# A two-layer decoder step: the order of the last projection's tiles, its weights' places and its residual loads

## The chip, the cores and the metric

The kernel runs on all 8 cores of one Trainium2 chip. Each core works on its own rows and there is no exchange between them. The metric is the device time in microseconds of the slowest core, from one launch.

A core has five engines with an instruction stream each: TensorE (PE, matmuls), VectorE (DVE), ScalarE (ACT), GpSimd (POOL) and SyncE (SP). They wait for each other on semaphores alone, and SyncE, ScalarE and GpSimd can issue DMA transfers.

## The reference

The reference is one inference step of a model of width 2048: a layer of gated linear attention, then a layer of sliding-window softmax attention, each with a residual add, and a final RMSNorm:

```
h1 = x  + gla(x) @ w_out_a
o  = sink_attention(q, k, v) * silu(z)          # of rmsnorm(h1)
h2 = h1 + o @ w_out_b                           # the last projection
y  = h2 * rsqrt(mean(h2 * h2) + 1e-6) * g_final # over 2048 columns
```

There are 4 prompts of 2048 tokens and 32 samples of 8 new tokens. A core computes 1024 prompt rows and 32 sample rows of y; beside y it gives recurrent states and key/value windows, which this change does not touch.

## The kernel before

**Tiles.** A core's rows of the second layer are 9 tiles: tiles 0 to 7 of 128 rows, tile 8 of the 32 sample rows (`HS`). The last projection multiplies `ozT` (the gated attention output, transposed, bf16, 16 slices of 128) with `w_out_b`, in 4 blocks of 512 output columns. The texts count the blocks 1 to 4, the code `blk` 0 to 3. A full tile of a block is 16 matmuls of 128x512 (`project`, lines 346 and 347), the 32-row tile 64 small ones (`quarters`, line 353).

**What stands ahead.** The attention goes in four groups of heads, nine tiles each: scores (`SC2`), their exponentials on ScalarE (`EX`), the tables' product on VectorE (`PM`), values and sums (`PV`), and the normed and gated result into `ozT` (`OZ`). Block 1 of the last projection is woven into the fourth group, two tiles behind it. Blocks 2, 3 and 4 follow, each over its nine tiles, block by block; TensorE's order is the Python loop at the end of `tensor`. The results go to PSUM banks 2 to 5 in turn.

**Weights.** All weights of 512 columns pass through two buffers, `wbuf[0]` and `wbuf[1]`, in the order of the list `WL`. GpSimd loads each in two halves (line 1538; a cast from float32 to bf16 on the way) as soon as the entry two places earlier has been used: block 3 after block 1's last matmul, block 4 after block 2's.

**Residual.** h1 was written to DRAM (`h1s`). SyncE loads it in pieces of 128x512 float32 into three buffers in turn, `hpa` for block 1 and `hpb` for blocks 2 to 4 (line 1676), each after VectorE has used the piece three places earlier. VectorE adds the piece to the PSUM bank and writes h2 (`H2A`; all of VectorE's tensor_tensor are recorded at line 1136). h2, 9 tiles of 2048 columns in float32, lies over regions that the attention used.

**Norm and store.** ScalarE squares and sums each h2 piece (`SQ3`, line 802). When block 3 is through, VectorE adds up the three partial sums of all tiles at once (`ss3b`, lines 1517 and 1519). For each tile of block 4 ScalarE then makes the scale in two small functions (Ln and Exp), and VectorE multiplies the tile's 2048 columns with the scale and `gfin` in one operation (`Y`, line 1139), one tile behind the adds. GpSimd stores each tile of y, 1 MB, when its `Y` is done (lines 1587 and 1589), and waits for the last to land. `gfin` is loaded by SyncE at line 1671.

Of the kernel before, what the change touches and what calls it, by code (L numbers as in the profile page):

```python
# [12 lines left out]
D = 2048  # L13
# [94 lines left out]
def build_program():  # L108
# [27 lines left out]
    with ExitStack() as st:  # L136
# [119 lines left out]
        hpa = [A.at(H2 + 55296 + 2048 * i, [128, 512], F32) for i in range(3)]  # L256
        hpb = [A.at(R2 + 14592 + 2048 * i, [128, 512], F32) for i in range(3)]
# [12 lines left out]
        HS = [(i, 32 if i == 8 else 128) for i in range(9)]  # L270
        PCHUNKS = [(0, 512), (512, 384)]
# [23 lines left out]
        WN = {name: n for n, (name, _, _) in enumerate(WL)}  # L295

# [30 lines left out]
        def tensor(e):  # L327
# [435 lines left out]
            def OB(blk, s, T):  # L763
                if s == 0:
                    e.wait_ge(*at(f"w{WN['ob', blk] % 2}", "ob", blk))
                if blk == 0:
                    e.wait_ge(*at("oz", 3, s))
                b = pick("ob" if blk else "proj", "ob", blk, s)
                if T == 32:
                    quarters(b, ozT, s * 128, wtile("ob", blk), 0, 16).then_inc(*done("ob", blk, s))  # L770
                else:
                    project(b, ozT, s * 128, T, wtile("ob", blk), 0, 512, "ob", blk, s)
                freed[b] = ("h2", blk, s)
# [21 lines left out]
            for blk in range(1, 4):  # L795
                for s, T in HS:
                    OB(blk, s, T)


        def scalar(e):  # L800
# [322 lines left out]
            for blk in range(1, 4):  # L1123
                for s, T in HS:
                    SQ3(blk, s, T)
                    if blk == 3:
                        e.wait_ge(*at("ss3b"))
                        e.wait_ge(*at("ss3", 3, s))
                        act(rs3[:T, s:s + 1], ss3[:T, s, 3:4], AF.Ln, scale=1.0 / D, bias=ss3b[:T, s:s + 1]).then_inc(*done("rs3l", s))
                        e.wait_ge(*at("rs3l", s))  # L1130
                        act(rs3[:T, s:s + 1], rs3[:T, s:s + 1], AF.Exp, scale=-0.5).then_inc(*done("rs3", s))


        def vector(e):
# [210 lines left out]
            for blk in range(4):  # L1345
                for slot, T in MS:
# [6 lines left out]
                    e.wait_ge(*at(f"xpc{m % 6}", blk, slot))  # L1353
# [158 lines left out]
            for blk in range(1, 3):  # L1512
                for s, T in HS:
                    H2A(blk, s, T)
            H2A(3, *HS[0])
            e.wait_ge(*at("ss3", 2, 8))
            e.reduce_sum(out=ss3b[:], in_=ss3[:, :, 0:3], axis=AX.X).then_inc(*done("ss3s"))
            e.wait_ge(*at("ss3s"))
            e.tensor_scalar(out=ss3b[:], in0=ss3b[:], scalar1=1.0 / D, scalar2=EPS, op0=ALU.mult, op1=ALU.add).then_inc(*done("ss3b"))
            e.wait_ge(*at("gfin"))  # L1520
            for s, T in HS[1:]:
                H2A(3, s, T)
                Y(*HS[s - 1])
            Y(*HS[8])


        def gpsimd(e):
# [54 lines left out]
            for blk in range(4):  # L1582
                wload(("ob", blk))
            for slot, T in HS:
# [5 lines left out]
            e.wait_ge(*at("yout", 8))  # L1590


        def sync(e):
# [15 lines left out]
            for h in range(4):  # L1609
# [18 lines left out]
            for blk in range(4):  # L1628
                for slot, T in MS:
# [7 lines left out]
                    if m >= 2:  # L1637
                        e.dma_start(out=xpc[m % 6][:T, :], in_=xrows(slot)[:, 512 * blk:512 * (blk + 1)]).then_inc(*dma(f"xpc{m % 6}", blk, slot))
# [27 lines left out]

            e.wait_ge(*at("qu", 3, 2, 3))
            for blk in range(4):
                if blk == 1:
                    e.wait_ge(*at("pvd", 3, 8))  # L1670
                    e.dma_start(out=gfin[:], in_=gfin_d).then_inc(*dma("gfin"))
                for s, T in HS:
                    m = blk * 9 + s
                    if m >= 3:
                        e.wait_ge(*at("h2", *divmod(m - 3, 9)))
                    e.dma_start(out=(hpb if blk else hpa)[m % 3][:T, :], in_=h1s[s * 128:s * 128 + T, 512 * blk:512 * (blk + 1)]).then_inc(*dma(f"hpc{m % 3}", blk, s))
# [137 lines left out]
```

## Time and profile before

| | us |
|---|---|
| median of 3 timed runs (lowest, highest) | 1270.13 (1269.12, 1271.28) |
| the profiled execution's own time | 1268.42 |
| its span on the slowest core, core 4 | 1266.9 |
| spans of the other cores | 1262.2 to 1265.9 |
| TensorE busy | 1207.3 (95%) |
| VectorE busy | 580.1 (46%) |
| ScalarE busy | 561.2 (44%) |
| GpSimd busy | 96.2 (8%) |

The profiled execution is one run; its span goes from the first to the last instruction of a core, and its own time is 1.5 us longer. All stretches and starts below are microseconds from the start of the span, of core 4 where no other is named. A busy TensorE is read from matmul records whose ends are modelled, so consecutive records overlap a little.

### The profile page before, as it was taken

The numbers are of one execution on the slowest core, as the hardware profiler recorded it, in microseconds if no ns is written. First come the engines' busy times: TensorE is split into PE (matmuls) and PEld (weight loads), VectorE is DVE, ScalarE is ACT, GpSimd is POOL, SyncE is SP. The second block draws the span as 40 slices with busy tenths as digits, with TensorE's granted clock in tenths as the row PEclk, the third lists the DMA queues.
The fourth block names the chain that finished last, engine by engine and source line by source line (L and its number), as shares of the span: only waits on it lengthen the run. The fifth ranks groups of instructions, "written<-read, shape, count | busy, mean of one in ns | idle before, by whom it ended". The sixth has DMA issues, their size and how long they took to land.

```text
span 1266.9 us, 23676 instructions; the slowest of 8 cores (1262.2 to 1266.9 us)
## 1 busy us (share of the span) xinstructions
PE 1207.3 (95%) x8471; PEld 657.5 (52%) x8550; DVE 580.1 (46%) x975; ACT 561.2 (44%) x1147; POOL 96.2 (8%) x130
## 2 busy tenths in 40 slices
PE   2899999999999999999999999999999999999995
PEld 2565675554454455445544454556655555554442
DVE  4464443136413632461365555532255555666237
ACT  6465432336606541652364334421147374766222
POOL 0000010000100100010001111100000000000001
PEclk9999999999999999999999999999999999999998
DMA  9958585342944474476439998637544445445869
GB/s 254 197 128 175 120 114 109 46 59 73 174 68 67 109 140 67 68 183 77 72 73 220 194 202 183 136 55 131 82 56 82 67 67 94 68 65 128 153 136 301
DMA packets 110776, 151.89 MB, mean 120 GB/s; under 512 B 5448, under 2 KB 84872, under 8 KB 108440
## 3 DMA queue, kind: packets, MB, share of 16 engines
q0 software_dynamic: 84016, 88.65, 45.9%
q1 hardware_dynamic: 26360, 61.60, 16.5%
q8 instruction: 72, 1.18, 0.4%
q14 instruction: 40, 0.33, 0.1%
q10 hardware_dynamic: 288, 0.14, 0.0%
HBM read 193.58 MB, written 29.10 MB: 176 GB/s over the span
## 4 chain that ended last, share of the span: by engine, by line
PE 92%; DMA 3%; issue 2%; ACT 2%; DVE 1%; DVEq 0%; SPq 0%; POOL 0%; ACTq 0%; POOLq 0%
PE ps L346 29%; PE ps L707 17%; PE ps L522 10%; PE ps L651 7%; PE ps L409 4%; PE ps L441 3%; PE ps L453 2%; PE ps L359 2%; PE ps L347 2%; PE ps L671 2%; DMA sb_wbuf<-w_in_a 2%; PE ps L747 1%; ACT arena L802 1%; PE ps L720 1%; PE ps L539 1%
## 5 line engine op out<-in xcount | busy, mean ns | idle before, releaser
L1136 DVE TENSOR_TENSOR arena<-ps,arena 128x512 f32<-128x512 f32 (+8 forms) x344 | 194.7, 569 | 447.8 <-PE ps L523 151.1
L802 ACT ACTIVATE arena<-arena 128x512 bf16<-128x512 f32 (+9 forms) x363 | 265.1, 751 | 272.9 <-DVE arena L1136 204.8
L346 PE MATMUL ps<-sb_wbuf,arena 128*128 128x512 bf16 x1658 | 381.1, 379 | 4.0 <-issue 1.9
L802 ACT ACTIVATE arena<-ps 128x512 bf16<-128x512 f32 (+9 forms) x343 | 176.3, 553 | 331.4 <-PE ps L347 98.6
L346 PEld LDWEIGHTS ps<-sb_wbuf,arena 128*128 128x128 bf16 (+1 forms) x1710 | 163.3, 98 | 196.1 <-issue 7.3
L707 PE MATMUL ps<-arena,sb_wbuf 128*128 128x384 bf16 (+1 forms) x1440 | 231.7, 314 | 0.0
L707 PEld LDWEIGHTS ps<-arena,sb_wbuf 128*128 128x128 bf16 x1440 | 139.0, 98 | 83.9 <-issue 13.5
L522 PE MATMUL ps<-arena,sb_wbuf 128*128 128x384 bf16 (+1 forms) x720 | 128.1, 330 | 0.0
L1136 DVE TENSOR_TENSOR arena<-ps,sb_gvec 128x512 bf16<-128x512 bf16 (+4 forms) x142 | 104.8, 777 | 49.0 <-PE ps L360 32.3
L1136 DVE TENSOR_TENSOR arena<-arena 128x1024 bf16<-128x1024 bf16 (+3 forms) x120 | 72.9, 614 | 58.9 <-ACT arena L802 54.3
L651 PE MATMUL ps<-sb_wbuf,arena 128*128 128x512 bf16 x416 | 97.0, 379 | 1.1 <-issue 0.2
L522 PEld LDWEIGHTS ps<-arena,sb_wbuf 128*128 128x128 bf16 x720 | 69.5, 98 | 47.3
L359 PE MATMUL ps<-sb_ident,arena 128*128 128x128 bf16 (+1 forms) x520 | 49.9, 230 | 29.1 <-DVE arena L1151 16.2
L1139 DVE SCALAR_TENSOR_TENSOR arena<-arena,ps 128x512 f32<-128x512 f32 x96 | 67.3, 743 | 15.5 <-PE ps L539 14.8
L359 PEld LDWEIGHTS ps<-sb_ident,arena 128*128 128x128 bf16 (+1 forms) x520 | 38.1, 104 | 51.4 <-issue 38.1
L651 PEld LDWEIGHTS ps<-sb_wbuf,arena 128*128 128x128 bf16 x432 | 40.5, 98 | 43.4 <-issue 0.8
L1538 POOL DMA_DIRECT2D sb_wbuf<-w_in_a x32 | 28.0, 886 | 415.1 <-PE ps L353 288.1
L409 PE MATMUL ps<-arena,sb_wbuf 128*128 128x384 bf16 (+1 forms) x251 | 50.2, 360 | 2.8 <-DMA sb_wbuf<-w_in_a 2.2
L441 PE MATMUL ps<-arena 128*128 128x256 bf16 x448 | 50.5, 275 | 0.2 <-DVE arena L1136 0.2
L441 PEld LDWEIGHTS ps<-arena 128*128 128x128 bf16 x448 | 43.9, 99 | 6.1 <-issue 0.6
L802 ACT ACTIVATE arena<-ps,sb_es 128x128 f32<-128x128 f32 (+1 forms) x144 | 40.3, 384 | 12.5 <-PE ps L757 12.0
L347 PE MATMUL ps<-sb_wbuf,arena 128*128 128x512 bf16 (+1 forms) x113 | 42.8, 379 | 0.1
(119 smaller groups left out, 848.7 us busy)
## 6 DMA issues: line engine op xcount, KB each, us to landing
sb_wbuf<-w_in_a POOLq DMA_DIRECT2D x26, 1024.0 KB, 17.6
arena<-xw SPq DMA_DIRECT2D x16, 1024.0 KB, 10.9
sb_wbuf<-w_in_b POOLq DMA_DIRECT2D x16, 1024.0 KB, 15.8
arena<-xw SPq DMA_DIRECT2D x36, 256.0 KB, 7.3
sb_wbuf<-w_in_a POOLq DMA_DIRECT2D x16, 512.0 KB, 21.7
arena<-st_in SPq DMA_DIRECT2D x16, 512.0 KB, 14.1
ssamp<-arena SPq DMA_DIRECT2D x16, 512.0 KB, 3.4
sb_wbuf<-w_out_a POOLq DMA_DIRECT2D x8, 1024.0 KB, 18.2
```

What stands on the lines that cost most here:

```text
L346: e.matmul(psum[b][:T, 0:nco], lhsT=xTt[:, k, c0:c0 + T], rhs=wt[:, k, wc:wc + nco], start=k == 0, stop=False)
L347: e.matmul(psum[b][:T, 0:nco], lhsT=xTt[:, 15, c0:c0 + T], rhs=wt[:, 15, wc:wc + nco], start=False, stop=True).then_inc(*done(*key))
L359: e.transpose(out=pv[:, j, :], in_=src(j), identity=ident[:T, :T])
L409: mm = e.matmul(psum[b][:, 0:n], lhsT=wbuf[0][:, k, wc:wc + 128], rhs=xTp[:, k, c0:c0 + n], start=k == 0, stop=k == 15)
L441: mm = e.matmul(psum[b][:, j * 256:(j + 1) * 256], lhsT=xbp[t][:, c0:c0 + 128], rhs=kdnp[:, t, :], start=t == 0, stop=t == 6)
L522: e.matmul(psum[b][:, 0:n], lhsT=wt[:, k, wc:wc + 128], rhs=xT[:, k, c0:c0 + n], start=k == 0, stop=False)
L651: e.matmul(psum[b][:, :], lhsT=ogT[:, k, c0:c0 + T], rhs=wt[:, k, :], start=k == 0, stop=False)
L707: e.matmul(psum[b][:, 0:n], lhsT=wt[:, k, blk * 128:(blk + 1) * 128], rhs=hbT[:, k, c0:c0 + n], start=k == 0, stop=False)
L802: return e.activation(out=out, in_=in_, func=func, **kw)
L1136: return e.tensor_tensor(out=out, in0=in0, in1=in1, op=op)
L1139: return e.scalar_tensor_tensor(out=out, in0=in0, scalar=scalar, in1=in1, op0=op0, op1=op1)
L1538: e.dma_start(out=wb[:, kh * 8:(kh + 1) * 8, off:off + nco], in_=src[:, kh * 8:(kh + 1) * 8, :]).then_inc(*dma(f"w{n % 2}", *name, *(() if ...
```

## The change

Nothing of what is computed changes. The parts:

- **Order.** Blocks 1 and 2 stay. Then come (3, tile 0), (3, tile 1), (4, tile 0), (4, tile 1), and from there blocks 3 and 4 alternate tile by tile, with the tiles in the order 2, 3, 8, 4, 5, 6, 7. TensorE, ScalarE and VectorE follow the one list `BS`.
- **Weights.** Block 3 gets a third place, `wob`, in the region that the attention's keys and tables used. GpSimd asks for it when the attention's last sums are done, and for block 4, into `wbuf[1]`, when block 1's last matmul is done.
- **h1.** `hpa` and `hpb` are gone. SyncE loads h1 straight to the place of h2, and the add reads and writes it there. Block 1's nine pieces are asked for when the third group's attention is done, block 2's nine when the fourth group's queries are; blocks 3 and 4 come as one piece of 1024 columns for each tile, three directly behind block 2's and six after block 4's weights have landed. The pieces count on ten semaphores by threes (`H1G`); an add waits for the last piece of its group.
- **Norm.** The partial sums are added up for each tile ahead of its last add (`SSB`). `Y` of a tile comes after the next tile's add of block 3.
- **Last tile.** Tile 7's first 1024 columns are multiplied with `gfin` on VectorE before its last add and with the scale on ScalarE after it; the other 1024 go through VectorE as before. ScalarE stores the first half itself, SyncE the second, 512 KB each. The other eight tiles are still stored by GpSimd.

The diff, cut to its core:

```diff
-        hpa = [A.at(H2 + 55296 + 2048 * i, [128, 512], F32) for i in range(3)]
-        hpb = [A.at(R2 + 14592 + 2048 * i, [128, 512], F32) for i in range(3)]
+        wob = A.at(R3, [128, 16, 512], BF16)
...
+        BT = (0, 1, 2, 3, 8, 4, 5, 6, 7)
+        BS = [(0, s) for s in range(9)] + [(1, s) for s in range(9)] + [(2, 0), (2, 1), (3, 0), (3, 1)] + [(b, s) for s in BT[2:] for b in (2, 3)]
+        H1G = ((0, 0, 0, 1, 1, 1, 2, 2, 2), (3, 3, 3, 4, 4, 4, 5, 5, 5), (6, 6, 6, 7, 8, 8, 9, 9, 7))
+        H1L = (2, 5, 8, 2, 5, 8, 2, 8, 5, 7)
...
+        OBW = [(wbuf[1], "w1"), (wbuf[0], "w0"), (wob, "wob"), (wbuf[1], "w1")]
...
 (tensor)
-            for blk in range(1, 4):
-                for s, T in HS:
-                    OB(blk, s, T)
+            for blk, s in BS[9:]:
+                OB(blk, *HS[s])
...
 (scalar)
+            for blk, s in BS[9:]:
+                T = HS[s][1]
+                SQ3(blk, s, T)
+                if blk == 3:
+                    e.wait_ge(*at("ss3b", s))
...
+            e.wait_ge(*at("rs3", 7))
+            e.wait_ge(*at("y", "hg"))
+            act(h2[:, 0:2, 7, :], h2[:, 0:2, 7, :], AF.Copy, scale=rs3[:, 7:8]).then_inc(*done("ya"))
+            e.wait_ge(*at("ya"))
+            e.dma_start(out=y_o[896:1024, 0:1024].rearrange("p (a b) -> p a b", b=512), in_=h2[:, 0:2, 7, :]).then_inc(*dma("yla"))
+            e.wait_ge(*at("yla"))
...
 (vector, H2A)
-                    tt(h2[:, blk, s, :], psum[b][:, :], hp[:, :], ALU.add).then_inc(*done("h2", blk, s))
+                    tt(h2[:, blk, s, :], psum[b][:, :], h2[:, blk, s, :], ALU.add).then_inc(*done("h2", blk, s))
...
+            def SSB(s, T):
+                e.wait_ge(*at("ss3", 2, s))
+                e.reduce_sum(out=ss3b[:T, s:s + 1], in_=ss3[:T, s, 0:3], axis=AX.X).then_inc(*done("ss3s", s))
+                e.wait_ge(*at("ss3s", s))
+                e.tensor_scalar(out=ss3b[:T, s:s + 1], in0=ss3b[:T, s:s + 1], scalar1=1.0 / D, scalar2=EPS, op0=ALU.mult, op1=ALU.add).then_inc(*done("ss3b", s))
+
+            for s, T in HS:
+                H2A(1, s, T)
             e.wait_ge(*at("gfin"))
+            todo = []
+            for blk, s in BS[18:]:
+                if blk == 2:
+                    H2A(2, *HS[s])
+                    for t in todo:
+                        Y(*HS[t])
+                    todo = []
+                    if s == 7:
+                        e.wait_ge(*at("ss3", 1, 7))
+                        tt(h2[:, 0:2, 7, :], h2[:, 0:2, 7, :], gfin[:, 0:1024].rearrange("p (a b) -> p a b", b=512), ALU.mult).then_inc(*done("y", "hg"))
+                else:
+                    SSB(*HS[s])
+                    H2A(3, *HS[s])
+                    todo.append(s)
+            e.wait_ge(*at("rs3", 7))
+            stt(h2[:, 2:4, 7, :], h2[:, 2:4, 7, :], rs3[:, 7:8], gfin[:, 1024:2048].rearrange("p (a b) -> p a b", b=512),
+                ALU.mult, ALU.mult).then_inc(*done("y", 7))
...
 (gpsimd)
-            for blk in range(4):
-                wload(("ob", blk))
-            for slot, T in HS:
+            wload(("ob", 0))
+            wload(("ob", 1))
+            for blk in (2, 3):
+                if blk == 2:
+                    e.wait_ge(*at("pvd", 3, 8))
+                    e.wait_ge(*at("qe", 3, 2, 3))
+                else:
+                    e.wait_ge(*at("ob", 0, 8))
+                src = w_out_b[:, 512 * blk:512 * (blk + 1)].rearrange("(k p) n -> p k n", p=128)
+                for kh in range(2):
+                    e.dma_start(out=OBW[blk][0][:, kh * 8:(kh + 1) * 8, :], in_=src[:, kh * 8:(kh + 1) * 8, :]).then_inc(
+                        *dma(OBW[blk][1], "ob", blk, *(() if kh else (0,))))
+            for slot in BT[:8]:
...
-            e.wait_ge(*at("yout", 8))
+            e.wait_ge(*at("yout", 6))
...
 (sync)
+            def h1in(blk, s, T):
+                n = 2 if blk == 2 else 1
+                e.dma_start(out=h2[:T, blk:blk + n, s, :], in_=h1s[s * 128:s * 128 + T, 512 * blk:512 * (blk + n)].rearrange("p (a b) -> p a b", b=512)).then_inc(
+                    *dma(f"res{H1G[blk][s]}", "h1", blk, s))
+
+            e.wait_ge(*at("oz", 2, 8))
+            e.wait_ge(*at("sz", 3, 2))
+            for s, T in HS:
+                h1in(0, s, T)
             e.wait_ge(*at("qu", 3, 2, 3))
+            for s, T in HS:
+                h1in(1, s, T)
+            for s in BT[:3]:
+                h1in(2, *HS[s])
+            e.wait_ge(*at("pvd", 3, 8))
+            e.dma_start(out=gfin[:], in_=gfin_d).then_inc(*dma("gfin"))
+            e.wait_ge(*at("w1", "ob", 3))
+            for s in BT[3:]:
+                h1in(2, *HS[s])
+            e.wait_ge(*at("y", 7))
+            e.dma_start(out=y_o[896:1024, 1024:2048].rearrange("p (a b) -> p a b", b=512), in_=h2[:, 2:4, 7, :]).then_inc(*dma("ylb"))
+            e.wait_ge(*at("ylb"))
```

## Rows read from the trace of the kernel before

**Rows 1.** Spans by core, with the mean granted TensorE clock.

```profile
core 4: 1266.9 us, clock 0.991
```

**Rows 2.** The page, part 4: shares of the chain of waits.

```profile
PE 92%; DMA 3%; issue 2%; ACT 2%; DVE 1%; DVEq 0%; SPq 0%; POOL 0%; ACTq 0%; POOLq 0%
```

**Rows 3.** TensorE's timeline: start, us, line, operation, count, [idle before]; block starts and end.

```profile
1166.19 3.19 PE L346 MATMUL ps<-sb_wbuf,arena 128*128 128x512 bf16 x14 [0.16 <-issue]
...
1250.86 0.38 PE L347 MATMUL ps<-sb_wbuf,arena 128*128 128x512 bf16 x1
1251.17 1.08 PE L353 MATMUL ps<-sb_wbuf,arena 128*32 128x128 bf16 x64
```

**Rows 4.** VectorE's timeline at the end of the kernel.

```profile
1228.13 0.17 DVE L1519 TENSOR_SCALAR sb_ss3b<-sb_ss3b 128x9 f32<-128x9 f32 x1
...
1251.42 0.69 DVE L1136 TENSOR_TENSOR arena<-ps,arena 128x512 f32<-128x512 f32 x1 [0.50 <-PE ps L347]
1252.03 2.34 DVE L1139 SCALAR_TENSOR_TENSOR arena<-arena,sb_rs 128x2048 f32<-128x2048 f32 x1
1254.29 1.17 DVE L1136 TENSOR_TENSOR arena<-ps,arena 32x128 f32<-32x128 f32 x4
1255.38 4.59 DVE L1139 SCALAR_TENSOR_TENSOR arena<-arena,sb_rs 128x2048 f32<-128x2048 f32 x2
```

**Rows 5.** GpSimd's timeline: the stores of tiles 6 and 7.

```profile
1254.93 0.71 POOL L1587 DMA_DIRECT2D y<-arena  x1 [2.74 <-DVE arena L1139]
1258.27 0.71 POOL L1587 DMA_DIRECT2D y<-arena  x1 [2.63 <-DVE arena L1139]
```

**Rows 6.** Landing of y's stores issued at 1254.93, then at 1258.27.

```profile
DMA to landing us min/median/max: 7.1/7.1/7.1
...
DMA to landing us min/median/max: 5.6/5.6/5.6
```

**Rows 7.** Closing drains at line 1690; SyncE's last load before its drain.

```profile
L1690 POOLq DRAIN  x1: 1620/1620/1620, 1265.0 to 1265.0; - x1
L1690 SPq DRAIN  x1: 7/7/7, 1246.0 to 1246.0; - x1
...
1245.28 0.32 SPq L1676 DMA_DIRECT2D arena<-h1s  x1
```

**Rows 8.** Loads of h1 (duration ns, first and last start); waits for them from 1080 on.

```profile
L1676 SPq DMA_DIRECT2D arena<-h1s x36: 317/320/433, 1126.5 to 1245.3; - x36
...
DVE arena L1136 <- DMA arena<-h1s: 6.2, 2, 3.3
```

**Rows 9.** Landing of weight pairs: block 1 on core 4, block 3 on core 1.

```profile
DMA to landing us min/median/max: 11.2/13.8/16.4
...
DMA to landing us min/median/max: 16.3/20.3/24.4
```

**Rows 10.** ScalarE: timeline rows, groups by form; landing of the 512 KB stores `ssamp`.

```profile
16.89 0.20 ACT L802 ACTIVATE sb_rs<-sb_rs 128x1 f32<-128x1 f32 x1
17.19 2.00 ACT L802 ACTIVATE arena<-arena,sb_rs 128x2048 bf16<-128x2048 f32 x1
...
1253.46 0.20 ACT L802 ACTIVATE sb_rs<-sb_rs 128x1 f32<-128x1 f32 x1
...
L802 ACT ACTIVATE arena<-arena 128x1024 bf16<-128x1024 f32 x16 | 16.8, 1052 | 0.2
L802 ACT ACT_TABLE_LOAD x17 | 21.8, 1283 | 44.5 <-PE ps L720 27.5 <-DMA arena<-xw 10.7 <-DVE arena L1136 5.7
...
DMA to landing us min/median/max: 2.8/3.4/5.9
```

**Rows 11.** TensorE's timeline around its wait in the fourth group's attention.

```profile
1100.83 0.62 PE L747 MATMUL ps<-arena 128*64 128x512 bf16 x4 [2.23 <-DVE arena L1136]
...
1101.61 4.29 PE L707 MATMUL ps<-arena,sb_wbuf 128*128 128x384 bf16 x15
1105.91 2.60 PE L707 MATMUL ps<-arena,sb_wbuf 128*128 128x384 bf16 x15
```

More of the change, by code:

```diff
@@ L764, in OB @@
                 if s == 0:
[L765 removed]
+                    e.wait_ge(*at(OBW[blk][1], "ob", blk))
                 if blk == 0:
@@ L769, in OB @@
                 if T == 32:
-                    quarters(b, ozT, s * 128, wtile("ob", blk), 0, 16).then_inc(*done("ob", blk, s))
+                    quarters(b, ozT, s * 128, OBW[blk][0], 0, 16).then_inc(*done("ob", blk, s))
                 else:
-                    project(b, ozT, s * 128, T, wtile("ob", blk), 0, 512, "ob", blk, s)
+                    project(b, ozT, s * 128, T, OBW[blk][0], 0, 512, "ob", blk, s)
                 freed[b] = ("h2", blk, s)
@@ L1120, in scalar @@
             SQ3(0, *HS[8])
[L1123 to L1131, printed above, removed]
+            for blk, s in BS[9:]:
[3 more added lines that the diff above has]
+                    e.wait_ge(*at("ss3b", s))
+                    e.wait_ge(*at("ss3", 3, s))
+                    act(rs3[:T, s:s + 1], ss3[:T, s, 3:4], AF.Ln, scale=1.0 / D, bias=ss3b[:T, s:s + 1]).then_inc(*done("rs3l", s))
+                    e.wait_ge(*at("rs3l", s))
+                    act(rs3[:T, s:s + 1], rs3[:T, s:s + 1], AF.Exp, scale=-0.5).then_inc(*done("rs3", s))
+            e.wait_ge(*at("rs3", 7))
[4 more added lines that the diff above has]
+            e.wait_ge(*at("yla"))
         def vector(e):
@@ L1510, in Y @@
                     ALU.mult, ALU.mult).then_inc(*done("y", s))
[L1512 to L1519, printed above, removed]
-            e.wait_ge(*at("gfin"))
[L1521 to L1524, printed above, removed]
+            def SSB(s, T):
[5 more added lines that the diff above has]
+                H2A(1, s, T)
+            e.wait_ge(*at("gfin"))
+            todo = []
[15 more added lines that the diff above has]
+                ALU.mult, ALU.mult).then_inc(*done("y", 7))
         def gpsimd(e):
@@ L1616, in sync @@
                     for slot, T in MS[:2]:
-                        e.dma_start(out=xpc[slot][:T, :], in_=xrows(slot)[:, 0:512]).then_inc(*dma(f"xpc{slot}", 0, slot))
+                        e.dma_start(out=xpc[slot][:T, :], in_=xrows(slot)[:, 0:512]).then_inc(*dma(f"res{slot}", 0, slot))
                 for j in range(4):
@@ L1637, in sync @@
                     if m >= 2:
-                        e.dma_start(out=xpc[m % 6][:T, :], in_=xrows(slot)[:, 512 * blk:512 * (blk + 1)]).then_inc(*dma(f"xpc{m % 6}", blk, slot))
+                        e.dma_start(out=xpc[m % 6][:T, :], in_=xrows(slot)[:, 512 * blk:512 * (blk + 1)]).then_inc(*dma(f"res{m % 6}", blk, slot))
                     if 10 <= m < 14:
```

23 lines of the change are left out of this document (7 added, 16 removed).

## The prediction

> **What bounds the kernel now.** I read the spans by core first. Core 4 is the slowest at 1266.9 us, at a granted clock of 0.991 [rows 1], so the sum is made on it. The page's chain of waits then gives TensorE 92% and DMA 3% of the span [rows 2]: only time taken from TensorE's stream or from the stretch behind its last matmul counts.
>
> TensorE's own timeline of the last projection says which. Blocks 2 to 4 run with one gap of 0.16 us each (the row of 1166.19 stands again at 1194.93 and 1223.67, so a block is 28.74 us). The last full tile ends at 1250.86 + 0.38 = 1251.24, the 32-row tile at 1251.17 + 1.08 = 1252.25 [rows 3]. Call 1252.25 E. Nothing in this stretch waits for the weights or for h1. Behind E lie 1266.9 - 1252.25 = 14.65 us without a matmul. There is nothing to win before E and up to 14.65 us behind it.
>
> How the 14.65 us are made, by VectorE and the ends: the add of tile 7, block 4, starts 0.18 us after its matmul (1251.42); the normalization of tile 6 runs 2.34 us and the next operation starts 2.26 us after it did (1252.03, 1254.29); the adds of the 32-row tile follow, and then the two normalizations of tiles 7 and 8 in a row, 4.59 us [rows 4]. GpSimd issues the 1 MB store of tile 6 at 1254.93 and that of tile 7 at 1258.27 [rows 5]; they land after 7.1 and 5.6 us, at 1262.0 and 1263.9 [rows 6]. The store of tile 8 follows, and only when all have landed does GpSimd's closing drain start, at 1265.0; it takes 1.62 us, and 0.3 us later the span is over [rows 7]. So the tail is three full normalizations in a row on one engine, a software-issued store behind another, and a drain.
>
> **The change, part by part.** The PE stream has the same 27 tiles in blocks 2 to 4 and the same weight loads, so E stays; only the order differs, and the last tile is a full one (tile 7, block 4) in place of the 32-row one. The 32-row tile is stored some 28 us before the end.
>
> *h1 loads.* 36 paced loads of one piece each, 1126.5 to 1245.3 [rows 8], become 9 for block 1 (issued before 1126.5 now, when the third group's attention is done), 9 for block 2, and 9 double ones for blocks 3 and 4. SyncE issues 27 in place of 36. What is saved is VectorE's wait for them, 6.2 us in all [rows 8], which lay beside matmuls, so zero; if the cover were gone it would be the same 6.2 us at most. Against that a burst of 12 loads now leaves at 1126.5, the moment at which block 2's weights are asked for. By the longest landing of [rows 9], 24.4 us, those would be there near 1152; TensorE reads them from 1166.0 on, 14 us later, and the three double loads that are new in the burst are 1.5 MB, under 10 us at the pace that follows. I take zero.
>
> *Weights.* Block 3 now goes to its own place and is asked for when the attention is over, two tiles of block 1 (3.455 + 1.1 us) ahead of 1166.0, so near 1161.5; block 4 near 1166.5, when block 1 frees its buffer. Block 3 is read at 1194.93, block 4 at 1194.93 + 2 x 3.455 = 1201.8, where before it was 1223.67. GpSimd has four 1 MB loads in a row. With nothing beside them a pair landed after 11.2 and 16.4 us, so the second half came 16.4 - 11.2 + 0.9 (issue distance) = 6.1 us behind the first; on core 1, beside h1 loads and its neighbour, after 16.3 and 24.4, a pace of 9.0 us [rows 9]. Four halves then end at 1161.6 + 11.2 + 3 x 6.1 = 1191.1 or at 1161.6 + 16.3 + 27 = 1204.9. SyncE holds the remaining h1 loads back until block 4 has landed, so only gfin lies beside; I take 1194, 8 us early, cost zero. The h1 loads behind that wait are first used at 1194.93 + 7 x 3.455 = 1219.1, so they have 25 us.
>
> The Trainium skill ("DMA: Bandwidth & Descriptors", the Bandwidth section) puts HBM at some 358 GB/s for one core; a half reads 2.1 MB of float32, and 2.1 MB in the 6.1 us of the row is 344 GB/s, so the trace agrees, and by the rule four halves and gfin's 1 MB (9.4 MB) would take 26.4 us and land near 1190, which speaks for no stall.
>
> *The pairs.* In 6.91 us (two tiles) VectorE now does two adds of 0.69, two small operations of 0.17 and one normalization of 2.34 [rows 4]: 4.1 us, covered. ScalarE has two squares and two small functions: covered. Without this cover the small operations would cost 8 more pairs of 0.35 us, 2.8 us. Stores of 1 MB leave every 6.91 us and no longer every 3.45, so that of tile 6 has the engines to itself.
>
> *The end, counted from E.* VectorE: the add of (3, tile 7) starts at E - 3.45 + 0.18 = -3.27; 0.61 later (1251.42 to 1252.03) normalization of tile 6, -2.66 to its successor at -0.40. That successor is new: half of tile 7 times gfin, 128x1024 float32 from two SBUF operands, which no row has. Bounds: 0.6 (as a 128x512 add) and 2.26 (as the full normalization); I take half the full one plus a little, 1.15, as width sets both rows. Then two small operations, 0.28 from one to the next, and the last add starts at -0.40 + 1.15 + 0.28 + 0.17 = +1.2, where the matmul alone would allow +0.18: this edit costs 1.0 us on the path. From the start of the add to the end of the second small ScalarE function is 1253.46 + 0.20 - 1251.42 = 2.25 [rows 4, 10], so the scale is there at +3.45. Now the halves run side by side: VectorE's 1024 columns, 1.2 us, to about +4.7; ScalarE's copy of the other 1024, 1.05 [rows 10], to +4.55. Both engines' queues issue at +4.65 and +4.8: 512 KB each, hardware-issued. Bounds for the landing: 2.8 and 5.9 of the 16 stores of the same 512 KB, median 3.4 [rows 10]; a hardware-issued pair beside a 1 MB store is in no row, so above I keep 7.1 [rows 6]. Tile 6's store is issued at -0.32 + 0.56 = +0.2 and lands at 5.8 to 7.3, still flowing at +4.8. In the tail of before, stores queued behind each other landed 1.9 us apart per MB [rows 6]; the second half therefore adds some 0.9 to 3.4: I take 4.3, landing at +9.1. SyncE has seven settled waits and its drain behind: from 1245.28 + 0.32 to 1246.0, 0.4 us; then 0.3 to the end [rows 7]. The tail is 9.8 us. GpSimd's drain of 1.62 starts at +7.3 at the latest and is over by +8.9: it has left the path.
>
> Sum: 14.65 - 9.8 = 4.85 us. The profiled execution took 1268.42 (span 1266.9 and 1.5 around it), so 1263.6; it lies 1.7 below the median of the three timed runs, 1270.13, from which I forecast 1265.3.
>
> A rule of the Trainium skill speaks against splitting the last store ("DMA: Bandwidth & Descriptors", "Issuing engines are not separate DMA queues"): ScalarE's and SyncE's transfers run on the same 16 engines, so two queues save issue time alone. With its fixed 2.0 us and bytes at 436 GB/s the two halves would be an estimated 2.0 + 2.4 = 4.4 us, and the forecast 1265.4; no row of before has such a pair.
>
> **The rivals.** *A, block 4's weights are late (slower).* At 1201.8 TensorE would stand. For: four halves in one queue, and the contended pace ends at 1204.9; eight cores ask at nearly the same time. Against: the load that caused most of that contention is held back. Price: the wait and a lower clock behind it. After a wait of 2.23 us in the attention (1100.83) the next 15 matmuls took 4.29 us where they take 2.60 [rows 11], so 1.7 on top. At 1204.9 that is 3.1 + 1.7 = 4.8, all of the gain, 1270.1: from there on it decides. With the first half only after 24.4, the longest landing of that row, it is 1161.6 + 24.4 + 27 = 1213.0, a stall of 11.2, and 1270.13 - 4.85 + 11.2 + 1.7 = 1278.2.
>
> *B, the end is bound by the stores.* The halves queue behind tile 6's and those of the neighbours, and land after 7.1, as tile 6's did: 2.8 longer, 1268.1. For: even the last store of tile 7, with less behind it, took 5.6 us. Against: the traffic ahead is half as dense.
>
> *C, ScalarE's copy needs a table first.* A load in mid-stream would be about 1.28 us (17 of them in the kernel, mean 1283 ns [rows 10]), so the copy ends at +5.85 and the total is 1.1 longer: 1266.4. Against: at 16.89 the same small function is followed by a scaled copy 0.3 us later with no load between [rows 10].
>
> *D, it doesn't do what it says:* the last add, held back by the new product on VectorE, by 2.26 and not 1.15: 1.1 longer, 1266.4 as well.
>
> **How the numbers follow.** Forecast 0.64, A 0.12, B 0.14, C and D 0.10. The own range of the forecast: cheapest terms (0.6 for the product, landing 2.8) give -0.55 and -1.5, 1263.2; dearest (landing 5.9) +1.6, 1266.9. The range reaches on to B: 1263.0 to 1269.0, leaving out A and the outermost. 0.2%, 2.5 us, is what a measurement can tell from nothing. Faster by more: the forecast but for runs that scatter (0.60), C and D (0.09), half of B (0.06), a little of A (0.02): 0.77. Within: 0.15, the rest of B and the mild end of A. Slower: 0.08, A with a stall of 6 us and more.
>
> **What would show it.** Right: TensorE's blocks 2 to 4 without a gap at the start of (4, tile 0); last matmul at the same distance from the start of block 2, 86.1 us; the last add 1.2 after E; a tail near 9.8 on the core that ends last; SyncE's or ScalarE's store as the last transfer. Wrong: an idle row of TensorE ended by a weight load (A); a landing of the halves above 6 us (B); a table load ahead of the last copy (C); the product on VectorE at 2.3 us (D); or E itself later, by matmuls that run at another pace when two weight places alternate.

## The result

The changed kernel is faster by 0.36%: the ratio to the kernel before is 0.9964 (95% interval 0.9952 to 0.9977), some 4.6 us of 1270. Two later comparisons on other occasions gave 0.9945 (0.9932 to 0.9958) and 0.9948 (0.9934 to 0.9962), so 4.6 to 7.0 us over the three; the forecast was 4.85. The median over all eight executions, 1268.18 us, includes three in which a die ran at a lower clock; the ratios leave these out, and the other five have a median of 1264.84 us, against 1265.3 forecast and 1270.36 for the kernel before. The profiled execution took 1262.66 us (before: 1268.42); the forecast for it was 1263.6.

Spans of the changed kernel by core; core 4's answers to [rows 1]:

```profile
core 0: 1256.5 us, clock 0.996
core 1: 1261.1 us, clock 0.994
...
core 4: 1260.8 us, clock 0.993
```

Core 1 ends last. Its timelines, TensorE (the start of (4, tile 0), then the last matmul), then VectorE, ScalarE, GpSimd and SyncE (start, us, what, [idle before]), answer to [rows 3 to 5]:

```profile
1201.27 3.40 PE L351 MATMUL ps<-sb_wbuf,arena 128*128 128x512 bf16 x15
...
1251.41 0.38 PE L352 MATMUL ps<-sb_wbuf,arena 128*128 128x512 bf16 x1
...
1249.12 2.34 DVE L1150 SCALAR_TENSOR_TENSOR arena<-arena,sb_rs 128x2048 f32<-128x2048 f32 x1
1251.38 1.22 DVE L1147 TENSOR_TENSOR arena<-arena 128x1024 f32<-128x1024 f32 x1
1252.51 0.15 DVE L1523 TENSOR_REDUCE sb_ss3b<-sb_ss 128x1 f32<-128x3 f32 x1
1252.76 0.15 DVE L1525 TENSOR_SCALAR sb_ss3b<-sb_ss3b 128x1 f32<-128x1 f32 x1
1252.94 0.69 DVE L1147 TENSOR_TENSOR arena<-ps,arena 128x512 f32<-128x512 f32 x1
1255.29 1.28 DVE L1150 SCALAR_TENSOR_TENSOR arena<-arena,sb_rs 128x1024 f32<-128x1024 f32 x1 [1.66 <-ACT sb_rs L806]
...
1254.98 0.20 ACT L806 ACTIVATE sb_rs<-sb_rs 128x1 f32<-128x1 f32 x1
1255.33 1.15 ACT L806 ACTIVATE arena<-arena,sb_rs 128x1024 f32<-128x1024 f32 x1
1256.56 0.47 ACTq L1141 DMA_DIRECT2D y<-arena  x1
...
1252.02 0.71 POOL L1619 DMA_DIRECT2D y<-arena  x1 [6.19 <-DVE arena L1150]
...
1193.71 3.26 SPq L1701 DMA_DIRECT2D arena<-h1s  x6
1256.64 0.38 SPq L1719 DMA_DIRECT2D y<-arena  x1
```

E, the end of the last matmul, is 1251.41 + 0.38 = 1251.79, and the tail behind it 1261.1 - 1251.79 = 9.3 us, where core 4 had 14.65 before. The add at 1252.94 waits for the gfin product (1251.38), not for a matmul: it starts 1.15 us after E. What ends the kernel are the landings of the two halves, ScalarE's first in this fence and then the two together (SyncE's is the shorter, 3.8):

```profile
DMA to landing us min/median/max: 4.2/4.2/4.2
...
DMA to landing us min/median/max: 3.8/4.0/4.2
```

ScalarE's half lands at 1256.56 + 4.2 = 1260.8, SyncE's at 1256.64 + 3.8 = 1260.4. The closing drains of the same core show that GpSimd's, which ended the kernel in [rows 7], now runs beside the chain:

```profile
L1734 POOLq DRAIN  x1: 1538/1538/1538, 1256.7 to 1256.7; - x1
L1734 ACTq DRAIN  x1: 8/8/8, 1260.9 to 1260.9; - x1
L1734 SPq DRAIN  x1: 13/13/13, 1260.9 to 1260.9; - x1
```

**A quantity that says more than the time.** E differs between 1244 and 1253 us over the cores and kernels here (all but experiment 8's), and by 2.5 to 7.0 us between the cores of one execution, from causes that lie ahead of the last projection and were not looked for. From block 1's last matmul to E it is 86.22 us before (core 0: 1161.71 to 1247.93) and 86.11 after (core 1: 1165.68 to 1251.79). So the rest goes by the tail, span less E, of each core, with its mean over the eight:

| kernel | tail, mean of 8 cores | lowest to highest | ratio to before (95%) |
|---|---|---|---|
| before | 15.42 | 14.65 to 17.29 | |
| h1 loads alone | 14.30 | 14.27 to 14.35 | 0.9988 (0.9978 to 0.9998) |
| changed, last tile whole, GpSimd stores it | 11.93 | 11.87 to 11.99 | 0.9969 (0.9957 to 0.9981) |
| changed, last tile whole, SyncE stores it | 10.13 | 10.09 to 10.19 | 0.9951 (0.9936 to 0.9965) |
| changed | 9.43 | 9.29 to 9.66 | 0.9964, 0.9945, 0.9948 |
| changed, gfin product early | 8.43 | 8.33 to 8.57 | 0.9944 (0.9932 to 0.9955) |
| changed, block by block | 15.66 | 14.96 to 16.07 | 1.0004 (0.9995 to 1.0013) |

Per core the change takes 15.42 - 9.43 = 6.0 us off. The time of the slowest core follows only as far as the core that has the latest E lets it: the time ratios of neighbouring rows have intervals that overlap or nearly do, and the order of the rows rests on the tails.

### The profile page after: what moved, and what is told of

It reads as the page before. It is cut to its first block, busy times and chain, and to the rows that moved or that the text cites. A ratio compares the mean times of both kernels' runs of the same rounds, so it can differ in the third digit from the quotient of the medians.

```text
span 1261.1 us, 23758 instructions; the slowest of 8 cores (1256.5 to 1261.1 us)
## 1 busy us (share of the span) xinstructions
PE 1212.8 (96%) x8550; PEld 656.9 (52%) x8550; DVE 582.2 (46%) x992; ACT 562.0 (45%) x1148; POOL 95.4 (8%) x129
## 4 chain that ended last, share of the span: by engine, by line
PE 91%; DMA 4%; ACT 2%; issue 1%; DVE 1%; SPq 0%; POOL 0%; DVEq 0%; ACTq 0%; POOLq 0%
PE ps L351 29%; PE ps L712 17%; PE ps L527 10%; PE ps L656 7%; PE ps L446 3%; PE ps L414 3%; DMA sb_wbuf<-w_in_a 2%; PE ps L458 2%; PE ps L364 2%; DMA arena<-xw 2%; PE ps L352 2%; PE ps L676 2%; PE ps L752 1%; PE ps L725 1%; ACT arena L806 1%
## 5 line engine op out<-in xcount | busy, mean ns | idle before, releaser
L351 PE MATMUL ps<-sb_wbuf,arena 128*128 128x512 bf16 (+1 forms) x1590 | 360.8, 379 | 0.0
L351 PEld LDWEIGHTS ps<-sb_wbuf,arena 128*128 128x128 bf16 (+1 forms) x1590 | 151.8, 98 | 182.2 <-issue 7.4
L712 PE MATMUL ps<-arena,sb_wbuf 128*128 128x384 bf16 (+1 forms) x1440 | 231.7, 314 | 0.0
L527 PE MATMUL ps<-arena,sb_wbuf 128*128 128x384 bf16 (+1 forms) x720 | 128.1, 330 | 0.0
L1147 DVE TENSOR_TENSOR arena<-arena 128x1024 bf16<-128x1024 bf16 (+4 forms) x121 | 74.1, 618 | 58.9 <-ACT arena L806 54.3
L656 PE MATMUL ps<-sb_wbuf,arena 128*128 128x512 bf16 x432 | 99.2, 379 | 0.1
L414 PE MATMUL ps<-arena,sb_wbuf 128*128 128x512 bf16 (+1 forms) x256 | 51.6, 362 | 0.3 <-DMA sb_wbuf<-w_in_a 0.3
## 6 DMA issues: line engine op xcount, KB each, us to landing
arena<-xw SPq DMA_DIRECT2D x16, 1024.0 KB, 10.5
```

The lines of the kernel that those rows point to most:

```text
L351: e.matmul(psum[b][:T, 0:nco], lhsT=xTt[:, k, c0:c0 + T], rhs=wt[:, k, wc:wc + nco], start=k == 0, stop=False)
L414: mm = e.matmul(psum[b][:, 0:n], lhsT=wbuf[0][:, k, wc:wc + 128], rhs=xTp[:, k, c0:c0 + n], start=k == 0, stop=k == 15)
L527: e.matmul(psum[b][:, 0:n], lhsT=wt[:, k, wc:wc + 128], rhs=xT[:, k, c0:c0 + n], start=k == 0, stop=False)
L656: e.matmul(psum[b][:, :], lhsT=ogT[:, k, c0:c0 + T], rhs=wt[:, k, :], start=k == 0, stop=False)
L712: e.matmul(psum[b][:, 0:n], lhsT=wt[:, k, blk * 128:(blk + 1) * 128], rhs=hbT[:, k, c0:c0 + n], start=k == 0, stop=False)
L1147: return e.tensor_tensor(out=out, in0=in0, in1=in1, op=op)
```

## Experiments

The edits are against the changed kernel where nothing else is said.

**1. The gfin product early** (`hg_early`, and once more beside the changed kernel).

```diff
                 if blk == 2:
+                    if s == 7:
+                        e.wait_ge(*at("ss3", 1, 7))
+                        tt(h2[:, 0:2, 7, :], h2[:, 0:2, 7, :], gfin[:, 0:1024].rearrange("p (a b) -> p a b", b=512), ALU.mult).then_inc(*done("y", "hg"))
                     H2A(2, *HS[s])
...
-                    if s == 7:
-                        e.wait_ge(*at("ss3", 1, 7))
-                        tt(h2[:, 0:2, 7, :], h2[:, 0:2, 7, :], gfin[:, 0:1024].rearrange("p (a b) -> p a b", b=512), ALU.mult).then_inc(*done("y", "hg"))
```

> The changed kernel with one edit: the product of tile 7's first half with gfin stands ahead of the add of (3, tile 7), in VectorE's idle time, and no longer behind tile 6's normalization. Theory (the tail is a chain: last add, scale, half product, store): the last add starts 0.2 us after the last matmul instead of 1.15, everything behind follows, tail 8.4 us on each core instead of 9.4, time 1.0 us below the changed kernel, about 5.6 below the kernel before. Rival (the end is set by tile 6's store still on the DMA engines): the halves are issued 1.0 earlier and land 1.0 us later after issue, 5.2 instead of 4.2, no gain.

> The early gfin product once more, beside the changed kernel on the same chip. Theory: tail 8.4 us, the median 1.0 us below the changed kernel's. Rival: where TensorE's last matmul falls differs by 4 us and more between cores of one execution, so the slowest core is set by that and the median does not show 1.0 us.

Core 4, first run: its span, TensorE's last matmul, VectorE's last add and SyncE's store.

```profile
core 4: 1258.3 us, clock 0.994
...
1249.40 0.38 PE L352 MATMUL ps<-sb_wbuf,arena 128*128 128x512 bf16 x1
...
1249.95 0.69 DVE L1147 TENSOR_TENSOR arena<-ps,arena 128x512 f32<-128x512 f32 x1 [0.18 <-PE ps L352]
...
1253.65 0.38 SPq L1719 DMA_DIRECT2D y<-arena  x1
```

The add now waits for TensorE and starts 0.17 us after E; the halves land after 4.0 and 4.4 us, little more than in the changed kernel, so tile 6's store was not in their way. The tail is 8.43 us in both runs, 1.00 below the changed kernel. In the second run, beside the changed kernel, the medians were 1260.33 and 1261.32 us, 0.99 apart, with ratios of 0.9938 (0.9924 to 0.9952) and 0.9948 (0.9934 to 0.9962). The theory holds; by the timed runs alone, whose intervals overlap, it would not be shown. This version is faster than the kernel before by its time, and than the changed kernel by its tail.

**2. The last tile whole, stored by SyncE.**

```diff
-            act(h2[:, 0:2, 7, :], h2[:, 0:2, 7, :], AF.Copy, scale=rs3[:, 7:8]).then_inc(*done("ya"))
...
-                        tt(h2[:, 0:2, 7, :], h2[:, 0:2, 7, :], gfin[:, 0:1024].rearrange("p (a b) -> p a b", b=512), ALU.mult).then_inc(*done("y", "hg"))
...
-            stt(h2[:, 2:4, 7, :], h2[:, 2:4, 7, :], rs3[:, 7:8], gfin[:, 1024:2048].rearrange("p (a b) -> p a b", b=512),
-                ALU.mult, ALU.mult).then_inc(*done("y", 7))
+            Y(*HS[7])
...
-            e.dma_start(out=y_o[896:1024, 1024:2048].rearrange("p (a b) -> p a b", b=512), in_=h2[:, 2:4, 7, :]).then_inc(*dma("ylb"))
+            e.dma_start(out=y_o[896:1024, :].rearrange("p (a b) -> p a b", b=512), in_=h2[:, :, 7, :]).then_inc(*dma("ylb"))
```

> The changed kernel with the last tile not split: no product ahead, one VectorE product of 2048 columns (2.34 us), one 1 MB store issued by SyncE. Theory: last add 0.2 us after the last matmul, product done at +4.85, store issued at +4.9, landing about 5.0 (4.2 for the halves, 4.6 for a 1 MB store of GpSimd in the changed kernel), 0.7 behind: tail 10.6, 1.2 us slower than the changed kernel. Rival (halving gains nothing because both halves share the DMA engines and the product ahead costs what the split saves): the same tail, 9.4.

The tail is 10.13, 0.7 longer than with halves; I had said 1.2, with a landing of 5.0. The rival falls too. On core 3 the add starts at E + 0.18, the product ends at +4.88, and 1 MB lands 4.5 us after its issue at 1254.72, where the later half took 4.2; SyncE's drain comes at 1259.7, 0.4 to 0.5 behind the landing. So halving saved 1.1 us of product (2.35 against 1.28) and 0.3 of landing, hid SyncE's last waits of 0.4 behind ScalarE's longer landing, and paid 1.0 for the gfin product in the wrong place: 0.8, and the tails of this core and of core 1 of the changed kernel are 0.8 apart.

**3. The last tile whole, stored by GpSimd** (against experiment 2).

```diff
-            for slot in BT[:8]:
+            for slot in BT:
...
-            e.dma_start(out=y_o[896:1024, :].rearrange("p (a b) -> p a b", b=512), in_=h2[:, :, 7, :]).then_inc(*dma("ylb"))
```

> As the kernel with the undivided last tile, but GpSimd stores it, as before the change. Theory: 0.6 us from the product to the issue, landing 5.0, then GpSimd's closing drain of 1.62 us and 0.3: tail 12.4, 1.8 us slower than with SyncE's store, 3.0 slower than the changed kernel. Rival (the drain is short when only one store is in flight, so that who issues doesn't matter): within 0.5 us of the kernel with SyncE's store.

Core 5, from the last product to the store and its landing, and then GpSimd's drain:

```profile
1253.70 2.35 DVE L1144 SCALAR_TENSOR_TENSOR arena<-arena,sb_rs 128x2048 f32<-128x2048 f32 x1 [1.65 <-ACT sb_rs L806]
...
1256.61 0.71 POOL L1608 DMA_DIRECT2D y<-arena  x1 [4.49 <-DVE arena L1144]
...
DMA to landing us min/median/max: 4.6/4.6/4.6
...
L1720 POOLq DRAIN  x1: 1620/1620/1620, 1261.2 to 1261.2; - x1
```

The store lands at 1261.2 and the drain of 1.62 us begins with it. The tail is 11.93, 1.8 longer than with SyncE's store, as expected: 0.56 us from the product to the issue instead of 0.07, and the drain in place of SyncE's waits. The theory's 12.4 was 0.5 too long, by the landing (4.6 for 5.0) among others. The drain does not shrink when one store alone is in flight; the rival falls.

**4. The alternation undone.**

```diff
-        BS = [(0, s) for s in range(9)] + [(1, s) for s in range(9)] + [(2, 0), (2, 1), (3, 0), (3, 1)] + [(b, s) for s in BT[2:] for b in (2, 3)]
+        BS = [(0, s) for s in range(9)] + [(1, s) for s in range(9)] + [(b, s) for b in (2, 3) for s in BT]
...
                     SSB(*HS[s])
                     H2A(3, *HS[s])
-                    todo.append(s)
+                    if s:
+                        Y(*HS[BT[BT.index(s) - 1]])
```

> The changed kernel with the alternation undone: block 3 over all nine tiles, then block 4, tiles in the new order with tile 7 last; h1 loads, weight places, the split last tile and its two stores stay. Theory (alternation matters because it takes tile 6's normalization and store off the end): VectorE has tile 6's normalization behind the last add, so the half product ends near +5.4, tile 6's 1 MB store leaves near +4.7 and lands after 7 us, GpSimd's drain of 1.62 us comes behind: tail 12.5 to 13.5, 3 to 4 us slower than the changed kernel. Rival (the split and the last tile's own stores bring the whole gain, order is indifferent): within 0.5 us of the changed kernel.

The gfin product stands ahead of `SSB` of tile 7 here. The whole gain is gone (1.0004), and the tail, 15.66, is 2 to 3 us longer than I had said. VectorE's timeline of core 3, with E at 1250.21 + 0.38 = 1250.59:

```profile
1246.21 0.69 DVE L1147 TENSOR_TENSOR arena<-ps,arena 128x512 f32<-128x512 f32 x1
1246.81 2.34 DVE L1150 SCALAR_TENSOR_TENSOR arena<-arena,sb_rs 128x2048 f32<-128x2048 f32 x1
1249.07 0.15 DVE L1523 TENSOR_REDUCE sb_ss3b<-sb_ss 128x1 f32<-128x3 f32 x1
...
1249.50 0.69 DVE L1147 TENSOR_TENSOR arena<-ps,arena 128x512 f32<-128x512 f32 x1
...
1253.93 0.69 DVE L1147 TENSOR_TENSOR arena<-ps,arena 128x512 f32<-128x512 f32 x1
1254.54 3.54 DVE L1150 SCALAR_TENSOR_TENSOR arena<-arena,sb_rs 128x2048 f32<-128x2048 f32 x2
```

No row has idle time ahead. A tile costs VectorE 1249.50 - 1246.21 = 3.29 us, with TensorE at 3.455, so a backlog hardly shrinks; the 32-row tile in mid-block, 1.0 us of TensorE and the same 3.3 to 3.8 of VectorE, had made one of over 2 us, and the gfin product puts 1.1 on top. The last add starts 3.3 us after E. My +5.4 for the half product had it at +1.2, by counting VectorE's work of the last tile alone.

**5. Block by block, with VectorE relieved.** Tile 8 first in block 4, one sum for all tiles, the gfin product in block 3.

```diff
+        B4 = (8, 0, 1, 2, 3, 4, 5, 6, 7)
+        BS = [(0, s) for s in range(9)] + [(1, s) for s in range(9)] + [(2, s) for s in BT] + [(3, s) for s in B4]
...
+                    H2A(3, *HS[s])
+                    if s == 8:
+                        e.wait_ge(*at("ss3", 2, 7))
+                        e.reduce_sum(out=ss3b[:], in_=ss3[:, :, 0:3], axis=AX.X).then_inc(*done("ss3s"))
...
+                    else:
+                        Y(*HS[B4[B4.index(s) - 1]])
```

> Block 3 over all tiles, then block 4, as in the block-by-block kernel, but VectorE relieved: tile 8 first in block 4, the partial sums of all tiles at once, the gfin product of tile 7's half in block 3. Theory (the block-by-block tail of 15.6 us is two things, VectorE late by 3 us at the last add, and tile 6's normalization and store behind it with GpSimd's drain): the last add starts 0.2 us after the last matmul, tile 6's store is issued at +3.7 and lands near +10.9, with the drain of 1.62 and 0.3 the tail is 12.5 to 13. Rival A (all of it was VectorE's lateness): tail 9.4 as in the changed kernel. Rival B (all of it is the order of the stores): 15.6 stays.

Core 7: its span, its last matmul, VectorE, the store of tile 6 and SyncE's half, the landing of tile 6's store and then the two together, and the drains.

```profile
core 7: 1263.5 us, clock 0.990
...
1249.60 0.38 PE L353 MATMUL ps<-sb_wbuf,arena 128*128 128x512 bf16 x1
...
1250.15 0.69 DVE L1148 TENSOR_TENSOR arena<-ps,arena 128x512 f32<-128x512 f32 x1 [0.50 <-PE ps L353]
1250.76 3.54 DVE L1151 SCALAR_TENSOR_TENSOR arena<-arena,sb_rs 128x2048 f32<-128x2048 f32 x2
...
1253.66 0.71 POOL L1621 DMA_DIRECT2D y<-arena  x1 [2.74 <-DVE arena L1151]
...
1254.37 0.38 SPq L1721 DMA_DIRECT2D y<-arena  x1
...
DMA to landing us min/median/max: 8.0/8.0/8.0
...
DMA to landing us min/median/max: 8.0/8.0/8.0
...
L1736 POOLq DRAIN  x1: 1538/1538/1538, 1261.8 to 1261.8; - x1
L1736 SPq DRAIN  x1: 7/7/7, 1262.8 to 1262.8; - x1
```

The last add is on time (+0.17) and the tail still 13.08 (12.24 to 13.68; ratio 0.9973, 0.9963 to 0.9984). So VectorE's lateness, the gfin product's place included, was 2.6 us of the 15.66, and 13.08 - 8.43 = 4.65 us, against the alternating kernel with the same early product, are what the alternation does at the end. Tile 6's store leaves at E + 3.68 beside the two halves and takes 8.0 us, with GpSimd's drain behind; in the changed kernel it leaves at +0.23 and takes 4.6. SyncE's half takes 8.0 us as well, where it took 4.0 in experiment 1, and SyncE is through at 1262.8, only 0.5 us ahead of the end of GpSimd's drain at 1261.8 + 1.54 = 1263.3. So most of the 4.65 us is stores in flight together, which is rival B of the prediction, and without GpSimd's drain they would still be there. This experiment's own rivals A and B both fall.

**6. The h1 loads alone**, in the kernel before (block by block, tiles 0 to 8, two weight buffers, whole tiles, GpSimd's stores), with the partial sums by tile.

```diff
-                    tt(h2[:, blk, s, :], psum[b][:, :], hp[:, :], ALU.add).then_inc(*done("h2", blk, s))
+                    tt(h2[:, blk, s, :], psum[b][:, :], h2[:, blk, s, :], ALU.add).then_inc(*done("h2", blk, s))
...
+            for s, T in HS:
+                h1in(1, s, T)
+            for s in BT[:3]:
+                h1in(2, *HS[s])
...
+            e.wait_ge(*at("w1", "ob", 2))
+            for s in BT[3:]:
+                h1in(2, *HS[s])
```

> The kernel before with the new h1 loads alone (straight into h2's place, double for blocks 3 and 4) and the partial sums by tile: block by block, tiles 0 to 8, weights through two buffers, whole normalizations, GpSimd stores all. Theory (h1's loads were hidden): TensorE's three blocks in 86.2 us, tail 15 to 16 us, ratio 1.000. Rival (the loads' traffic had a price, in the late stores above all): stores of y land after 5 us instead of 8 since no h1 loads lie beside them, tail 1 to 2 us shorter, ratio 0.999. A second rival: the small sums for each tile fill VectorE, a backlog of 1 to 2 us at the end, ratio 1.001.

The first rival is right, in direction and about in size. The tail is 14.27 to 14.35 on every core, 1.1 below before in the mean, and the ratio 0.9988 (0.9978 to 0.9998). Core 1, landings of three late stores of y, then the last store (the 32-row tile, 256 KB) and its landing; the kernel before first, then this one:

```profile
DMA to landing us min/median/max: 7.0/9.5/10.4
...
1256.97 0.54 POOL L1589 DMA_DIRECT2D ys<-arena  x1 [1.64 <-DVE arena L1139]
...
DMA to landing us min/median/max: 7.0/7.0/7.0
```

```profile
DMA to landing us min/median/max: 4.6/4.6/4.7
...
1255.48 0.54 POOL L1606 DMA_DIRECT2D ys<-arena  x1 [1.65 <-DVE arena L1144]
...
DMA to landing us min/median/max: 3.6/3.6/3.6
```

The pieces of h1 for block 4 were loaded beside the stores of y, until 1245.3 on core 4 [rows 8] and until 1241.6 on core 1. Core 1's four stores issued between 1230.6 and 1240.9 landed after 10.5 to 11.9 us. The three above left after its last load of h1 had been issued: they waited behind the stores that had queued up, 10.4, 9.5 and 7.0 us, and the backlog had not gone when the last store left. Without the loads 1 MB lands in 4.6 us, and the spread of the tails, 14.65 to 17.29, is gone too. The last store took 4.3 to 7.0 us over the cores of the kernel before, 5.1 in the mean, and 3.5 to 3.6 here: 1.5 us less. Against that it leaves 8.8 us after E instead of 8.4 (core 1: 1255.48 - 1246.68 and 1256.97 - 1248.61), since the 32-row tile's two small sums now stand between two normalizations. So the second rival is right in kind, at 0.4 us, and 1.5 - 0.4 gives the 1.1.

**7. The last pieces smaller**, on top of experiment 1: the 2048 columns in four pieces of 512, each with its own product and store on ScalarE or SyncE.

```diff
+            for a in range(2):
+                act(h2[:, a, 7, :], h2[:, a, 7, :], AF.Copy, scale=rs3[:, 7:8]).then_inc(*done("ya", a))
+                e.wait_ge(*at("ya", a))
+                e.dma_start(out=y_o[896:1024, 512 * a:512 * (a + 1)], in_=h2[:, a, 7, :]).then_inc(*dma("yla", a))
...
+            for a in (2, 3):
+                stt(h2[:, a, 7, :], h2[:, a, 7, :], rs3[:, 7:8], gfin[:, 512 * a:512 * (a + 1)], ALU.mult, ALU.mult).then_inc(*done("y", 7, a))
...
+            for a in (2, 3):
+                e.wait_ge(*at("y", 7, a))
+                e.dma_start(out=y_o[896:1024, 512 * a:512 * (a + 1)], in_=h2[:, a, 7, :]).then_inc(*dma("ylb", a))
```

> The kernel with the early gfin product, and the last tile's final products and stores in pieces of 512 columns: ScalarE copies and stores blocks 1 and 2, VectorE multiplies blocks 3 and 4, SyncE stores them. Theory (the last landing counts from the last issue and shrinks with the piece): the last pieces of 256 KB land after about 3.2 us instead of 4.2, but ScalarE's issue of 0.47 us stands between its two copies and its last piece leaves 0.6 later: tail 8.1 instead of 8.4, 0.3 us faster than the early product alone. Rival (a landing is mostly a fixed delay behind the last byte of all that is in flight): tail 8.9, 0.5 slower.

The tail is 8.98 (8.49 to 9.61), 0.55 above that of experiment 1, the size that the rival gave. On core 6 the last piece of ScalarE leaves at 1254.69, 4.58 after E instead of 3.8, and the four pieces of 256 KB land after 3.7 to 4.3 us, about as long as 512 KB take. Over the cores they land after 3.1 to 4.7 us, a scatter whose cause is open; on no core was the tail shorter than the shortest of experiment 1 (8.49 against 8.33). In time it can't be told from the others (0.9941, 0.9928 to 0.9954).

**8. Block 4's weights late.**

```diff
-                    e.wait_ge(*at("ob", 0, 8))
+                    e.wait_ge(*at("ob", 1, 7))
```

> The changed kernel with block 4's weights asked for only after (2, tile 7), 27.6 us after block 2's start instead of at it; TensorE needs them 35.6 us after that start. Landing of the second half 17.3 us after the first request when alone, up to 25 beside a neighbour. Theory (weights that arrive late stall TensorE and cost the clock behind it too): idle of 9.6 to 17 us at (4, tile 0), and 1.7 more for the lower clock: 11 to 19 us slower than the changed kernel. Rival (only the wait counts, the clock stays): 9.6 at the low end, with no matmuls longer than 379 ns behind it.

The changed kernel itself ran again beside experiments 6 to 8, and once more beside experiment 5 and the second run of experiment 1:

> The changed kernel itself once more, on the chip of this call's other kernels, to compare them with it. Tail 9.4 us on every core, ratio to the kernel before 0.996.

> The changed kernel once more, as the measure for the two others of this call. Tail 9.4 us on every core; ratio to the kernel before 0.9945 to 0.9964, where the two calls so far put it.

Its tails were 9.45 us both times (9.34 to 9.51).

TensorE's timeline of core 0 at (4, tile 0), a stretch behind it (us, busy times, PEclk, DMA share, GB/s), and the same matmuls on core 1:

```profile
1198.52 0.38 PE L352 MATMUL ps<-arena 128*128 128x512 bf16 x1
1209.11 6.32 PE L351 MATMUL ps<-sb_wbuf,arena 128*128 128x512 bf16 x15 [10.21 <-DMA sb_wbuf<-w_out_b]
1215.26 0.38 PE L352 MATMUL ps<-sb_wbuf,arena 128*128 128x512 bf16 x1
...
1209.00:1212.00 3.00, 2.90 (x7) 1.02 (x8) 0.00 (x0) 0.00 (x0) 0.00 (x0) 0.50 0.39 60
...
1208.99 4.79 PE L351 MATMUL ps<-sb_wbuf,arena 128*128 128x512 bf16 x15 [9.96 <-DMA sb_wbuf<-w_out_b]
```

On core 0 an idle time of 10.2 us, and behind it 15 matmuls in 6.32 us instead of 3.40, at a granted clock of 0.50 (1.2 GHz) to begin with: 13.1 us together. Over the eight cores the idle time is 6.2 to 10.2 us, mostly below the 9.6 to 17 that I had said, and the 15 matmuls take 1.4 to 2.9 us more than 3.40, not in the order of the idle times: core 1 lost 1.4 after 10.0. I had said 1.7; the rival falls. The median is 1274.37 us against 1261.32 for the changed kernel on the same occasion, 13.05 more. So the stall of the prediction's rival A is real where it occurs, at the price of its length and 1.4 to 2.9 us; the tail behind it stays 9.44 in the mean.

## Why the forecast was right, and where its steps were off

**TensorE's stream stays: right.** 86.22 and 86.11 us from block 1 to E.

**Weights: right.** I put block 4's landing at 1194; SyncE, which waits for it, goes on at 1193.71 on core 1. (4, tile 0) starts at 1201.27 without idle time, 7.6 us later. On no core of the three profiled executions is TensorE idle for more than 0.16 us in blocks 2 to 4, so rival A did not occur.

**The chain behind E, term by term.** The last add at +1.15 (said +1.2); the gfin product 1.22 us, 1.13 to the next start (1.15); scale ready at +3.39 (3.45); half product 1.28 (1.2) and copy 1.15 (1.05); issues at +4.77 and +4.85 (4.65 and 4.8); landings 4.2 and 3.8 us (4.3). ScalarE's half lands 0.4 us after SyncE's, so SyncE's waits, 0.4 us, end together with it, at 1260.9, and add nothing. Tail 9.3 for 9.8. The halves landed in less than the 7.1 of rival B, nothing was loaded between ScalarE's small function at 1254.98 and its copy (C), and the gfin product took 1.1 us and not 2.26 (D).

On the split last store the trace agrees, nearly, with what the prediction drew from the Trainium skill ("DMA: Bandwidth & Descriptors"). The formula of its section "Anatomy of one DMA", a fit for stores and loads that GpSimd issues, gave an estimated 4.4 us for the MB of both halves, beside 4.2 measured. By "Issuing engines are not separate DMA queues" two queues save issue time alone, where experiment 2 shows 0.3 us less of landing as well; the gain of the split is in the product.

**Mis-sized: tile 6's store.** Said to land 5.6 to 7.1 us after its issue; it took 4.6. With GpSimd off the path the time did not suffer. But the 4.3 for the halves was built on this store still flowing beside them, and it had landed at 1252.02 + 4.6 = 1256.6, just as they were issued: that 4.3 came near 4.2 and 3.8 is luck.

**Missed: the h1 loads' price.** "I take zero" was wrong. I asked whom the loads made wait (VectorE, hidden) and not what else used the DMA engines while they ran. Experiment 6 puts it at 1.5 us of the last landing. The sum was not upset by it, since it sets a measured tail, with the loads in it, against one built up from E.

**Missed: which core stands for the kernel.** I worked on core 4's tail because its span was the longest. It had the shortest tail of the eight, 14.65 against a mean of 15.42; its span was the longest through a late E. Per core the change is worth 6.0, not 4.85: 0.77 of the difference is core 4's short tail, and 0.37 the tail after (9.43 for 9.8). Both misses made the gain too small, so that the first comparison came to 4.6, beside 4.85, is in part luck; the two later ones lie above. That the comparisons differ, 4.6 and then 6.6 to 7.0, fits a slowest core drawn anew in each execution, but where the scatter of E comes from was not tried.

**The parts of the 6.0 us**, by experiments 6, 3, 2 and the table: h1 loads off the stores 1.1, small sums by tile included; alternation, with the 32-row tile away from the end, 14.30 - 11.93 = 2.4; SyncE in GpSimd's place 1.8; halves 0.7, which would be 1.7 with the product in its right place. In the second the last store leaves 5.4 us after E and not 8.8, and with 1 MB takes 4.6 and not 3.6; what the order of the blocks and what the 32-row tile's place gave of it was not separated. My sum had it, with tile 6's normalization ahead of E and its store landed in time. What the sum did not have is that with the small sums by tile and the 32-row tile in mid-block VectorE falls behind where the blocks do not alternate; that came out in experiment 4.

## What to carry to other kernels

Where a normalization and a store follow each tile, let the last two blocks of a projection alternate by tile: here it halved the rate at which the finishing engine and the stores had to keep up, and left one tile's work for the end. A load that nobody waits for still has a price if it shares the DMA engines with the stores that end the kernel, so move loads ahead of them. Compare the distance from the last matmul to the end core by core when the start of that stretch scatters by more than the effect.

## What the runs showed of the hardware

- GpSimd's closing drain took 1.54 to 1.62 us behind its last DMA, also where one store alone was in flight (experiment 3); SyncE's and ScalarE's behind their stores took 7 to 13 ns.
- The last stores of the kernels with alternating blocks landed after 3.1 to 4.7 us (four of 256 KB), 3.8 to 4.6 us (two of 512 KB) and 4.5 to 4.6 us (one of 1 MB). In block 4 of the kernel before 1 MB took 5.6 to 11.9 us, beside loads of h1 or behind the stores that these had held up; beside two halves it took 8.0 on core 7 of experiment 5.
- After 10.2 us without a matmul on core 0 of experiment 8 the granted clock stood at 0.50 and the next 15 matmuls took 2.9 us more; after 10.0 us on core 1 it was 1.4 more, and after 2.2 us idle in the kernel before 1.7 [rows 11].
